# Scores of two attention heads issued together from 64 rows each, in a hybrid decoder layer on eight cores

## What was changed

`q_even`, `q_odd` and their zero fills go; one copy `q_t` holds all of q transposed. The scores of both heads of a group are issued together, head by head in turn for each half of the keys: each matmul takes 64 rows of `q_t` and `k_t`. The even head's scores go to banks 2 and 3, the odd head's to 0 and 1. To free banks 0 and 1 the key tiles and the first memory keys move to banks 7, 2 and 3, the SGU's u to bank 7, and its mixed rows to bank 6. The waits follow the banks.

```diff
--- before.py
+++ after.py
@@ -124,9 +124,9 @@
         x_lo = sb("x_lo", [P, NK, S], F32R)
 
 
-        k_t, u_row, vg_row, q_even, q_odd, q_row, ws_raw = overlay(
+        k_t, u_row, vg_row, q_t, _, q_row, ws_raw = overlay(
             ("k_t", [P, SBW // P, S], F32), ("u_row", [P, SW], F32), ("vg_row", [P, SW], F32),
-            ("q_even", [P, SBW // P, P], F32), ("q_odd", [P, SBW // P, P], F32), ("q_row", [P, SBW], F32),
+            ("q_t", [P, SBW // P, P], F32), ("at_q_row", [P, SBW // P, P], F32), ("q_row", [P, SBW], F32),
             ("ws_raw", [P, G, P], F32))
         *_, keep = overlay(("at_k_t", [P, SBW // P, S], F32), ("at_gated", [P, 2, SW], F32), ("at_q", [P, 2, SBW], F32),
                            ("keep", [P, S], F32))
@@ -284,7 +284,10 @@
             return 4 + t % 4
 
         def key_bank(idx):
-            return (2, 3)[idx] if idx < 2 else idx % 2
+            return (2, 3)[idx] if idx < 2 else 7
+
+        def score_bank(n):
+            return bank(2 - 2 * (n % 2), 2)
 
         units = {}
         for names, plain, rounded in (("A", ring_a, ring_a_r), ("I", ring_i, ring_i_r), ("J", ring_j, ring_j_r),
@@ -429,7 +432,7 @@
                    "c22", "c12", "gate", "hid", "hid_sums", "stored", "raw", "down_sums", "rights_stored")
         down = sems("down", "product", "copied", "added")
         mix = sems("mix", "v", "v_done", "k", "k_done", "q_done", "vg", "u", "bn", "stats", "rstd", "centred", "gained",
-                   "vn", "mixed", "out_a", "const", "ws_raw", "masked", "ws_turned", "ws", "padded", "q_turned", "q_full")
+                   "vn", "mixed", "out_a", "const", "ws_raw", "masked", "ws_turned", "ws", "q_turned", "q_full")
         sb_att = sems("sb", "z", "keep", "suffix", "attn", "turned", "attn_t", "av")
         xkv = sems("xkv", "k", "k_done", "v", "v_done")
         xatt = sems("xatt", "q_done", "q_turned", "q_full", "logits", "max", "neg", "probs", "recip", "scaled", "turned",
@@ -456,7 +459,7 @@
             return (ring_used, used(N_V + 1)) if m == NT - 1 else (mix["v"], m + 1)
 
         def mem_key_bank(j):
-            return j % 2 if j < 4 else 6 + j % 2
+            return (7, 2, 3, 2)[j] if j < 4 else 6 + j % 2
 
         def mem_value_bank(cb, t):
             return (7, 3)[t] if cb == 0 else t
@@ -715,12 +718,6 @@
                     rstd_h(pool, norm1, TILES[m], D, m)
 
 
-            pool.wait_ge(norm1["normed"], NT - 1)
-            pool.wait_ge(norm1["rstd_h"], NT)
-            pool.memset(q_even[HD:P, :, :], 0.0).then_inc(mix["padded"], 1)
-            pool.wait_ge(mix["padded"], 1)
-            pool.memset(q_odd[0:HD, :, :], 0.0).then_inc(mix["padded"], 1)
-            pool.wait_ge(mix["padded"], 2)
             pool.wait_ge(mix["ws_raw"], 16)
             pool.affine_select(out=ws_raw[:, :, :], in_=ws_raw[:, :, :], compare_op=ALU.is_ge, fill=0.0, base=0,
                                pattern=[[0, G], [-1, P]], channel_multiplier=1).then_inc(mix["masked"], 1)
@@ -1018,7 +1015,7 @@
             keys_part(1)
             next_hi(N_K[1])
             act.wait_ge(ring_used, used(N_U + 1))
-            act.activation(u_row[:, :], bank(1), ACT.Gelu_apprx_tanh).then_inc(mix["u"], 1)
+            act.activation(u_row[:, :], bank(7), ACT.Gelu_apprx_tanh).then_inc(mix["u"], 1)
 
 
             def mem_keys(j):
@@ -1036,7 +1033,7 @@
             for n in range(SBH):
                 if n:
                     attended(n - 1)
-                z = bank(2, 2)
+                z = score_bank(n)
                 act.wait_ge(sb_att["z"], n + 1)
                 act.activation(beta[:, n % 2, :], z, ACT.Sigmoid)
                 if n:
@@ -1392,10 +1389,7 @@
 
 
             dve.wait_ge(mix["q_turned"], 1)
-            dve.wait_ge(mix["padded"], 2)
-            turned_q = bank(6).rearrange("p (c t) -> p c t", t=P)
-            dve.tensor_copy(q_even[0:HD, :, :], turned_q[0:HD]).then_inc(mix["q_full"], 1)
-            dve.tensor_copy(q_odd[HD:P, :, :], turned_q[HD:P]).then_inc(mix["q_full"], 1)
+            dve.tensor_copy(q_t[:, :, :], bank(6).rearrange("p (c t) -> p c t", t=P)).then_inc(mix["q_full"], 1)
             next_lo(N_U)
 
 
@@ -1426,7 +1420,7 @@
                 dve.wait_ge(mix["u"], 1)
                 for g in range(G):
                     at = slice(g * GD, (g + 1) * GD)
-                    dve.scalar_tensor_tensor(u_row[:, at], bank(7)[:, at], small[:, g:g + 1], u_row[:, at],
+                    dve.scalar_tensor_tensor(u_row[:, at], bank(6)[:, at], small[:, g:g + 1], u_row[:, at],
                                              ALU.add, ALU.mult).then_inc(mix["out_a"], 1)
 
 
@@ -1790,10 +1784,10 @@
             def keys_part(idx):
                 b, n = divmod(idx, 4)
                 split_ready(N_K[b])
-                if idx in (2, 3):
-                    pe.wait_ge(mix[("vg", "u")[idx - 2]], 1)
-                elif idx >= 4:
-                    pe.wait_ge(mix["k_done"], idx - 1)
+                if idx == 2:
+                    pe.wait_ge(mix["u"], 1)
+                elif idx > 2:
+                    pe.wait_ge(mix["k_done"], idx)
                 h = idx % 2
                 mm = cols_group(pe, bank(key_bank(idx)), N_K[b], n // 2, x_hi, x_lo, slice(h * HALF, (h + 1) * HALF))
                 if n == 3:
@@ -1816,21 +1810,25 @@
             mm.then_inc(mix["ws_turned"], 1)
             own_rows(0, N_VG, x_hi, x_lo, own)
             keys_part(1)
-            own_rows(1, N_U, x_hi, x_lo, own)
-
-
-            def scores(n):
-                pe.wait_ge(mix["k_done"], 2 * (n // 2) + 2)
-                if n:
-                    pe.wait_ge(sb_att["keep"], n)
+            own_rows(7, N_U, x_hi, x_lo, own)
+
+
+            def scores(g):
+
+                pe.wait_ge(mix["k_done"], 2 * g + 2)
+                if g:
+                    pe.wait_ge(sb_att["keep"], 2 * g)
                 else:
-                    pe.wait_ge(mix["q_full"], 2)
-                q = (q_even, q_odd)[n % 2]
-                z = bank(2, 2)
+                    pe.wait_ge(mix["q_full"], 1)
+                    pe.wait_ge(mix["vg"], 1)
+                heads = [(2 * g + odd, slice(odd * HD, (odd + 1) * HD)) for odd in range(2)]
                 for c in range(0, S, BANK):
-                    pe.matmul(z[:, c:c + BANK], q[:, n // 2, :], k_t[:, n // 2, c:c + BANK], start=True, stop=c + BANK < S)
-                pe.matmul(z[:, S - P:S], ident_bf[:, :], causal_neg[:, :], start=False, stop=True)\
-                  .then_inc(sb_att["z"], 1)
+                    for n, rows in heads:
+                        pe.matmul(score_bank(n)[:, c:c + BANK], q_t[rows, g, :], k_t[rows, g, c:c + BANK], start=True,
+                                  stop=c + BANK < S)
+                for n, rows in heads:
+                    pe.matmul(score_bank(n)[:, S - P:S], ident_bf[:, :], causal_neg[:, :], start=False, stop=True)\
+                      .then_inc(sb_att["z"], 1)
 
             def turns(n):
                 pe.wait_ge(sb_att["attn"], n + 1)
@@ -1844,6 +1842,8 @@
 
             def values(n):
                 pe.wait_ge(sb_att["attn_t"], n + 1)
+                if n == 0:
+                    pe.wait_ge(mix["out_a"], G)
                 for j in range(NT):
                     mm = pe.matmul(bank(6)[:, n * HD:(n + 1) * HD], attn_t[:, j * P:(j + 1) * P],
                                    v_sb[:, j, n * HD:(n + 1) * HD], start=j == 0, stop=j == OWN)
@@ -1853,9 +1853,13 @@
                 b, c = divmod(j, 2)
                 if c == 0:
                     split_ready(N_MK[b])
-                if j < 2:
+                if j == 0:
                     pe.wait_ge(mix["k_done"], K_GROUPS)
-                elif j < 4 or j >= 6:
+                elif j == 1:
+                    pe.wait_ge(sb_att["keep"], SBH - 1)
+                elif j == 3:
+                    pe.wait_ge(xkv["k_done"], 2)
+                elif j >= 6:
                     pe.wait_ge(xkv["k_done"], j - 1)
                 elif j == 5:
                     pe.wait_ge(xkv["v_done"], 1)
@@ -1866,13 +1870,14 @@
                     mm.then_inc(xkv["k"], 1)
 
             for n in range(SBH):
-                scores(n)
+                if n % 2 == 0:
+                    scores(n // 2)
                 if n == 0:
                     pe.wait_ge(mix["vn"], 1)
                     pe.wait_ge(mix["ws"], 1)
                     for g in range(G):
                         at = slice(g * GD, (g + 1) * GD)
-                        mm = pe.matmul(bank(7)[:, at], ws_t[:, g, :], vg_row[:, at], start=True, stop=True)
+                        mm = pe.matmul(bank(6)[:, at], ws_t[:, g, :], vg_row[:, at], start=True, stop=True)
                     mm.then_inc(mix["mixed"], 1)
                 if n + 2 < K_GROUPS:
                     keys_part(n + 2)
```

## The computation

```python
SB_HEAD_DIM = 64
SB_HEADS = SB_WIDTH // SB_HEAD_DIM          # 512 // 64 = 8
def stick_breaking_attention(q, k, v):
    """q, k, v: (B, H, S, Dh). A[t,s] = sigmoid(z_ts) * prod_{s<j<t} (1 - sigmoid(z_tj)), s < t."""
...
        z = jnp.einsum('bhtd,bhsd->bhts', qb, kb,
                       preferred_element_type=jnp.float32) * scale
...
        log_beta = jax.nn.log_sigmoid(z)
        log_1m = jnp.where(strict, jax.nn.log_sigmoid(-z), 0.0)
        suffix = lax.cumsum(log_1m, axis=log_1m.ndim - 1, reverse=True) - log_1m
        a = jnp.where(strict, jnp.exp(log_beta + suffix), 0.0)
        outs.append(jnp.einsum('bhts,bhsd->bhtd', a.astype(v.dtype), vb))
```

## Where the time went without the edit

| what | value |
|---|---|
| three runs | 1030.99, 1049.1, 1105.79 us; median 1049.1 |
| the profiled execution | 1029.02 us; span of its slowest core 1027.3 us, of the others from 1017.8 |
| PE busy | 986.1 us, 96% of the span |
| PE weight loads | 820.8 us, 80% |
| VectorE, ScalarE, GpSimd busy | 609.8, 475.9, 335.8 us |
| granted TensorE clock | 0.985 to 0.992 of full, by core |
| chain that ended last | PE 84%, DMA 5%, POOL 4%, DVE 3% |

### One profiled run, no edit

The page is one execution under the profiler, slowest core; times in us unless marked ns, Lnnn a source line. Parts: engine busy times, 40 slices in busy tenths (PEclk is TensorE's granted clock), DMA queues, the critical chain, the costliest instruction groups (busy, mean ns, idle before and its releaser), DMA issues.

```text
span 1027.3 us, 12112 instructions; the slowest of 8 cores (1017.8 to 1027.3 us)
## 1 busy us (share of the span) xinstructions
PE 986.1 (96%) x4666; PEld 820.8 (80%) x4666; DVE 609.8 (59%) x557; ACT 475.9 (46%) x615; POOL 335.8 (33%) x284
## 2 busy tenths in 40 slices
PE   3999999999999999999899999999999999989996
PEld 2987788888888888878788888888778898877885
DVE  5894555656645455552573516775364387569885
ACT  5742333333343333351564315644543476558773
POOL 3787687787735525503000000542001001002000
PEclk9999999999999999999999999999999999999998
DMA  8136686786633323354996627523552189999990
GB/s 274 55 117 220 246 288 232 256 277 230 225 113 113 122 73 112 136 182 141 320 334 220 204 82 246 183 84 95 180 186 82 44 285 263 262 300 278 301 340 37
DMA packets 110041, 198.71 MB, mean 193 GB/s; under 512 B 6432, under 2 KB 58144, under 8 KB 109984
## 3 DMA queue, kind: packets, MB, share of 16 engines
q1 hardware_dynamic: 108400, 192.70, 57.0%
q10 hardware_dynamic: 1584, 5.24, 2.1%
HBM read 157.03 MB, written 40.89 MB: 193 GB/s over the span
## 4 chain that ended last, share of the span: by engine, by line
PE 84%; DMA 5%; POOL 4%; DVE 3%; ACT 1%; issue 1%; SPq 1%; POOLq 0%; DVEq 0%; ACTq 0%
PE ps L1592 26%; PE ps L1594 26%; PE ps L1593 26%; POOL hid_sums L675 1%; DMA down_steps<-hid_sums 1%; PE ps L1848 1%; PE ps L1831 1%; DMA unit_raw<-in_ffn_w_gate 1%; POOL down_sums L687 1%; POOL block_sums L640 1%; DMA down_raw<-in_ffn_w_down 1%; PE ps L1842 1%; PE ps L1720 1%; DVE ring_def_r L1176 1%; DMA ring_def<-down_steps 1%
## 5 line engine op out<-in xcount | busy, mean ns | idle before, releaser
L1592 PE MATMUL ps<-rights,left_ring 128*128 128x512 f32 (+1 forms) x636 | 243.4, 383 | 4.9 <-ACT sum L884 2.5
L1593 PE MATMUL ps<-rights,left_ring 128*128 128x512 f32 (+1 forms) x636 | 242.9, 382 | 0.0
L1594 PE MATMUL ps<-rights,left_ring 128*128 128x512 f32 (+1 forms) x636 | 242.9, 382 | 0.0
L1592 PEld LDWEIGHTS ps<-rights,left_ring 128*128 128x128 f32 x636 | 120.1, 189 | 29.6 <-DVE left_ring L1233 4.2
L1594 PEld LDWEIGHTS ps<-rights,left_ring 128*128 128x128 f32 x636 | 120.1, 189 | 23.0
L1593 PEld LDWEIGHTS ps<-rights,left_ring 128*128 128x128 f32 x636 | 120.2, 189 | 22.6
L1233 DVE TENSOR_TENSOR left_ring<-block_sums,left_ring 128x512 fp32r<-128x512 f32 x84 | 86.2, 1033 | 51.3 <-ACT left_ring L837 51.3
L1233 DVE TENSOR_TENSOR left_ring<-unit_raw,left_ring 128x512 fp32r<-128x512 f32 x63 | 65.2, 1037 | 56.3 <-ACT left_ring L837 56.3
L837 ACT ACTIVATE left_ring<-unit_raw 128x512 fp32r<-128x512 f32 x63 | 39.0, 630 | 120.9 <-PE ps L1594 57.3
L640 POOL TENSOR_TENSOR block_sums<-unit_raw 128x512 f32<-128x512 f32 x42 | 62.8, 1495 | 54.8 <-DVE left_ring L1233 51.1
L837 ACT ACTIVATE left_ring<-block_sums 128x512 fp32r<-128x512 f32 x84 | 52.5, 626 | 38.3 <-PE ps L1594 34.2
(11 more groups left out here) (409 smaller groups left out, 2277.7 us busy)
## 6 DMA issues: line engine op xcount, KB each, us to landing
ring_def<-down_steps SPq DMA_DIRECT2D x25, 512.0 KB, 8.0
unit_raw<-in_ffn_w_gate SPq DMA_DIRECT2D x22, 512.0 KB, 6.9
unit_raw<-in_ffn_w_up SPq DMA_DIRECT2D x22, 512.0 KB, 6.7
down_raw<-in_ffn_w_down SPq DMA_DIRECT2D x11, 1024.0 KB, 5.8
down_steps<-down_sums SPq DMA_DIRECT2D x11, 1024.0 KB, 5.9
down_steps<-hid_sums SPq DMA_DIRECT2D x11, 768.0 KB, 4.9
ring_def<-in_w_in SPq DMA_DIRECT2D x14, 512.0 KB, 4.8
ring_gh<-down_steps SPq DMA_DIRECT2D x12, 512.0 KB, 12.9
```

The costliest lines, as they stand in the source:

```text
L1592: pe.matmul(dst, lh, rh, start=first, stop=False, skip_group_check=read_on_the_way)
L1593: pe.matmul(dst, lh, rl, start=False, stop=False, skip_group_check=read_on_the_way)
L1594: return pe.matmul(dst, ll, rh, start=False, stop=last, skip_group_check=read_on_the_way)
```

## On the chip

Run time went down by 0.5%.

The change made the kernel 0.5% faster: ratio to the kernel before 0.995, 95% interval 0.9936 to 0.9965, which of some 1030 us is 5.2 us (3.6 to 6.6). The medians of seven runs each are 1024.5 us against 1047.5 us. They differ by more only because in some executions of either kernel one die is granted a lower clock; the ratio leaves these out, and the chip on which three of the four experiments ran showed it in every execution, so their times of 1083 to 1087 us stand only beside the 1086.3 us of the kernel before there, and beside the spans of cores 0 to 3, the least slowed.

The account below looks back on a forecast made before the run. TensorE was taken to bound the kernel around the scores. Pairs at 3.44 - 2.15 = 1.29 us saved gave 5.2 us in all, little lost to other chains: 5 us off 1049.1, so 1044 us, range 1023 to 1054.

Parts of the forecast that it names:

- What leaves TensorE leaves the span: Around the scores: TensorE works without a gap, so work removed there shortens the span, 5.2 us in all.
- No other chain takes over: Odd heads: copy plus beta, keep, scan and product, 6.6 us, fit beside TensorE's 7.2 us by half a microsecond.
- Five slots a pair: Scores: only neighbours of different heads overlap, some five slots of 0.43 us instead of eight; 1.29 us saved a pair.
- The cost of changing shape: Scores: each change between array shapes costs something; named only in the rival, within its near 1 us a pair.
- Full overlap: Scores: a pair would cost 1.72 us instead of 3.44, 6.9 us less in all; the prediction expected less.
- its rival: Scores: halves don't overlap, shape changes cost, odd heads wait for the scan; near 1 us a pair, 1053 us; no chance given.

## Afterwards

### Why the prediction was right, with one wrong step and one missing cost

The prediction was that the kernel becomes some 5 us faster (5.2 us by its sum); it became 0.5% faster, 5.2 us of 1030 (interval 3.6 to 6.6). The time it named, 1044 us, was 5 us off a median of 1049.1, and the median measured was 1024.5 us, 20 us lower and 1.5 us above the lower end of the range, 1023 to 1054. That the time fell inside says little for the forecast: seven runs of the kernel before alone spread from 1027.3 to 1118.9 us. What can be judged is the difference and its terms.

**Main cause, shown.** Two heads' scores now run at the same time in the two halves of the array's rows. A pair of heads takes TensorE 1.92 us for its eight score records and 2.02 us with the masks, where two heads took 2 x 1.75 us. With the odd head read from the even head's rows, and nothing else changed, the pair took 3.73 us and the stage 79.9 us instead of 73.1; with the zero-padded 128-row copies back, in the new order and banks, 3.52 us and 78.8 us, against 79.0 of the kernel before. (The stage is the stretch from the first score record to the last transposes.) With a mask over all rows put between the two heads the gain was gone: a pair took 4.03 us, the stage 81.1 us, and the kernel was no faster than before (ratio 1.0025, interval 0.9996 to 1.0055).

**What leaves TensorE leaves the span: right.** The stage shrank by 5.8 us, and the later stages gave back 0.7 of them. The loads that wait for the last use of x were issued 4.5 us earlier, counted from the first score.

**No other chain takes over: right.** It was foreseen that for an odd head 6.6 us of copy, sigmoids, scan and product stand beside 7.2 us of TensorE's work. In the trace the products of the odd heads ended 0.56 to 0.86 us before the transposes that need them, and TensorE waited nowhere in the loop.

**Five slots a pair: wrong.** The prediction took the two records of one product to follow each other and only neighbours of different heads to overlap, so that a pair takes five slots of 0.43 us, 2.15 us. The trace shows four: both heads' records start 7 ns apart in every slot, one slot a pair fewer than forecast, 1.7 us less in all. Five slots follow only if records start in the order of the program, and that does not hold here: with all of the even head's products issued ahead of the odd head's, where in order starts would need six slots, the pair still took four and 2.02 us. The Trainium skill, TensorE: Matmul & The Clock Gate, "Part 3: Packing small matmuls — row/col tiling", says that matmuls start strictly in program order; for products in different halves of the rows this run differs from it, and the measurement decides. The Trainium skill, TensorEngine Tiling (Array Packing), "Key Properties", says that different tiles run weight loads and matmuls in parallel, independently; with that the traces agree, down to 7 ns between starts.

**The cost of changing shape: missing from the sum.** Full overlap would give 6.9 us. The first 64-row record starts 0.20 us behind the last transpose instead of 0.11, its slot is 0.53 us instead of 0.43, and the mask comes 0.52 us after the last score instead of 0.43. That is 0.28 to 0.29 us a pair, 1.1 to 1.2 us in all. The run with 64-row records that don't overlap (both heads read from one half of the rows, stage 79.9 us), against the one with 128-row records (zero-padded copies, 78.8 us), gives 1.1 us for the same thing. The Trainium skill, TensorEngine Tiling (Array Packing), "Key Properties", says that a change of tiling mode drains the engine; the longer slots on both sides agree. So it is luck that 5.2 us were forecast and 5.2 measured: one slot a pair too many (0.43 us, 1.7 in all) stood against no cost for the change of shape (1.2 us) and nothing for the 0.7 us given back later. The prediction had named a cost of changing shape only in its rival, together with halves that don't overlap, and put nothing in the sum for it.

**The 0.7 us given back: a longer stretch at the lower clock, what set it off is open.** They arise some 85 us behind the attention, where TensorE has waited 3.4 us for VectorE and starts the last feed-forward. Windows of the kernel before (core 3), after (core 4), and after (core 2), the same distance behind the loop (counted from the start of its last transposes); the columns are us, busy time of PE, PEld, DVE, ACT, POOL, granted clock, DMA share, GB/s:

```profile
922.00:926.00 4.00, 4.00 (x13) 3.31 (x14) 2.85 (x3) 2.89 (x4) 1.51 (x1) 0.58 0.96 284
926.00:930.00 4.00, 4.00 (x19) 3.21 (x18) 4.00 (x3) 3.92 (x4) 3.92 (x2) 1.00 1.04 281
```

```profile
915.60:919.60 4.00, 4.00 (x12) 3.28 (x13) 2.85 (x3) 2.86 (x4) 1.48 (x1) 0.50 1.06 339
919.60:923.60 4.00, 4.00 (x15) 3.19 (x14) 4.00 (x3) 3.63 (x3) 3.92 (x2) 0.74 1.07 216
```

```profile
912.90:916.90 4.00, 3.92 (x13) 3.28 (x14) 2.85 (x4) 2.70 (x4) 1.39 (x1) 0.61 0.87 274
916.90:920.90 4.00, 4.00 (x18) 3.00 (x18) 4.00 (x3) 4.00 (x3) 3.92 (x2) 1.00 1.03 311
```

Behind that wait the granted clock is at its lower level, 1.2 GHz, and in the kernel after it came back to 2.4 GHz later. Seven of eight cores show 0.74 to 0.79 in the second window and end 189.4 to 189.5 us behind the loop; core 2 shows 0.61 and 1.00, as the kernel before does, and ends 188.7 us behind it. The records place the difference there and nowhere else. In all 24 cores of three profiled executions (the kernel before, after, and with a mask between the heads) the 401st matmul record behind the last transposes starts 71.3 us behind their start, to 0.1 us; the 501st starts 100.2 to 100.6 us behind in the kernel before, 101.2 to 101.3 us in the seven cores and 100.5 us in core 2; from there to the end it is 88.2 to 88.3 us in every core. The kernel with the mask goes the same way: the core whose clock was back at full in the second window ends 188.4 us behind the loop, the seven with 0.82 to 0.92 end 189.1 to 189.5 us. So these 0.7 us are no work of the changed stage. Why the clock stayed low for longer in these cores, and whether the change has to do with it, no run tested.

### What to carry to other kernels

Where TensorE bounds the kernel, products whose contraction fits 64 rows should read their operands where they lie, one in the lower and one in the upper half, instead of being padded to 128 rows: here eight float32 records then took 1.92 us instead of 3.44. All runs wrote the two heads to different PSUM banks; one bank for both was not tried. What counts is that nothing over 128 rows stands between the products; their order among each other did not matter, and a mask between them took all of the gain. As each group paid 0.29 us for the change of shape, larger groups should pay it less often (an inference: no run grouped more than two heads). Check the chain beside it: this one fitted by 0.56 us in its tightest head.

### What was not expected of the hardware

- Score records of the two halves start together even when the program has two products of one half ahead of the first of the other: 13 ns apart in every slot, 7 ns when the products alternate.
- A 64-row float32 product that runs alone costs more than one over 128 rows with zeros: 1.91 us against 1.72 us for a head's four records, since the change of shape is paid in front and behind.
